# Dividing the softmax probabilities by their sums on GpSimd ahead of the transposes, with a third score buffer

## The edit

The exponentials stay f32, in place in the score buffer. VectorE takes 1/sum of each unit (before: of each pair), and GpSimd multiplies the 128x1536 exponentials by it into the bf16 buffer that the DMA transposes (`probabilities`). `spread`, `reciprocals`, `split` and `gates` go, with the identity; `finish` multiplies the output of `values` with the gate itself. A score buffer is free once GpSimd has read it, and there are three. `values` comes two units later in the loop, so four of the sixteen (before: three) lie behind it, among the output projection's tiles.

```diff
 GATE_ROW = {"gm": 0, "gp": 4, "gc": 6}
-W_CONV, W_SQ, W_PX, W_CKV, W_KR, W_RS, W_ROPE, W_ALL = 0, 3088, 5648, 6672, 8720, 9744, 11792, 12816
+W_CONV, W_SQ, W_PX, W_CKV, W_KR, W_RS, W_ROPE, W_ALL = 0, 3088, 5648, 6672, 8720, 9744, 11792, 13328
 def win_slot(l, li):
...
         lowest = sb("lowest", (128, 4), F32)
         sums = sb("sums", (128, 4), F32)
         rec = sb("rec", (128, 4), F32)
-        rhi = sb("rhi", (128, 4), BF)
-        rlo = sb("rlo", (128, 4), BF)
         vtok = hT[:, :, :].rearrange("p a b -> p (a b)")[:, 0:6144]
         cqT = [work[:, W_CONV + i * 1024:W_CONV + (i + 1) * 1024] for i in range(3)]
...
         rs = [work[:, W_RS + i * 1024:W_RS + (i + 1) * 1024] for i in range(2)]
         ropeA, ropeB = work[0:64, W_ROPE:W_ROPE + 512], work[0:64, W_ROPE + 512:W_ROPE + 1024]
-        ssb = [work[:, i * 1536:(i + 1) * 1536] for i in range(2)]
+        ssb = [work[:, o:o + 1536] for o in (0, 1536, W_ROPE)]
         prob = [work[:, W_SQ + i * 768:W_SQ + (i + 1) * 768].bitcast(BF) for i in range(4)]
         prob.append(hT[:, :, :].rearrange("p a b -> p (a b)")[:, 6144:7680])
         probT = [work[:, W_CKV + i * 1536:W_CKV + (i + 1) * 1536].bitcast(BF).rearrange("p (k q) -> p k q", k=12)
                  for i in range(3)]
-        recT = [work[:, W_ROPE + i * 256:W_ROPE + (i + 1) * 256] for i in range(2)]
-        gateR = [work[:, W_ROPE + 512 + i * 256:W_ROPE + 512 + (i + 1) * 256] for i in range(2)]
         sqx = [work[:, W_SQ:W_SQ + 2048].bitcast(BF).rearrange("p (a b) -> p a b", a=8), mixT[:, :, 0:512]]
         mscale = [work[:, o + i * 512:o + (i + 1) * 512].bitcast(BF) for o, n in ((W_CONV, 6), (W_PX, 2)) for i in range(n)]
...
                                    start=False, stop=True)
                 ins.then_inc(sig("pe_s", ("S", l, u)), 1)
-            def spread(l, p):
-
-                b, free = banks.take(("O", l, p), bank=6 + p % 2)
-                for s, v in at("pe", free, ("rlo", l, p), "poolconst"):
-                    e.wait_ge(s, v)
-                for t in range(2):
-                    c = (2 * p + t) % 4
-                    out = psG[b][:, 256 + t * 128:256 + (t + 1) * 128]
-                    e.matmul(out, rhi[:, c:c + 1].broadcast_to([128, 128]), ident[:, :], start=True, stop=False)
-                    ins = e.matmul(out, rlo[:, c:c + 1].broadcast_to([128, 128]), ident[:, :], start=False, stop=True)
-                ins.then_inc(sig("pe_r", ("R", l, p)), 1)
-
             def values(l, p):
                 _, h, _ = unit(2 * p)
+                b, free = banks.take(("O", l, p), bank=6 + p % 2)
                 for kt in range(12):
-                    for s, v in at("pe", ("v out", l, kt), ("PT", l, 2 * p), ("PT", l, 2 * p + 1), ("recT", l, p)):
-                        e.wait_ge(s, v)
-                    ins = e.matmul(psG[6 + p % 2][:, 0:256], vtok[:, kt * 512 + h * 128:kt * 512 + (h + 1) * 128],
+                    for s, v in at("pe", free, ("v out", l, kt), ("PT", l, 2 * p), ("PT", l, 2 * p + 1)):
+                        e.wait_ge(s, v)
+                    ins = e.matmul(psG[b][:, 0:256], vtok[:, kt * 512 + h * 128:kt * 512 + (h + 1) * 128],
                                    probT[p % 3][:, kt, :], start=(kt == 0), stop=(kt == 11))
                 ins.then_inc(sig("pe_o", ("Ofull", l, p)), 1)
...
                     for i in {2: (0, 1), 3: (2, 3), 4: (4, 5), 5: (6,)}.get(s, ()):
                         ramp_piece(l, i)
-                    if s >= 6 and s % 2 == 0:
-                        values(l, (s - 6) // 2)
-                    if s >= 5 and s % 2 == 1:
-                        spread(l, (s - 5) // 2)
+                    if s >= 8 and s % 2 == 0:
+                        values(l, (s - 8) // 2)
                 banks.turn = 0
                 wout(l, 0, 0, 6)
+                values(l, 12)
+                wout(l, 0, 1, 6)
                 values(l, 13)
-                spread(l, 14)
-                wout(l, 0, 1, 6)
                 wout(l, 0, 2, 6)
+                wout(l, 0, 3, 6)
                 values(l, 14)
-                spread(l, 15)
-                wout(l, 0, 3, 6)
                 wout(l, 0, 4, 6)
                 wout(l, 0, 5, 6)
                 values(l, 15)
...
             def exps(l, u):
-                for s, v in at("act", ("Sc", l, u), ("PT", l, u - 5) if u > 4 else ("win used", l, 5),
-                               ("rec", l, (u - 4) // 2) if u > 3 else ("rec", l - 1, 15) if l else None,
-                               ("pool", l, 1, 1), ("qr", l, 3, 1), ("st", l, 0)):
-                    e.wait_ge(s, v)
-                e.activation(out=prob[u % 5], in_=ssb[u % 2], func=AF.Exp, scale=-1.0, bias=lowest[:, u % 4:u % 4 + 1],
+                for s, v in at("act", ("Sc", l, u), ("rec", l, u - 4) if u > 3 else ("rec", l - 1, u + 28) if l else None):
+                    e.wait_ge(s, v)
+                e.activation(out=ssb[u % 3], in_=ssb[u % 3], func=AF.Exp, scale=-1.0, bias=lowest[:, u % 4:u % 4 + 1],
                              accum_out=sums[:, u % 4:u % 4 + 1]).then_inc(sig("a_exp", ("exp", l, u)), 1)
-
-            def reciprocals(l, p):
-
-                for s, v in at("act", ("R", l, p), ("gateR", l, p - 2) if p > 1 else ("qr out", l, 3, 1)):
-                    e.wait_ge(s, v)
-                e.activation(out=recT[p % 2], in_=psG[6 + p % 2][:, 256:512],
-                             func=AF.Copy).then_inc(sig("a_r", ("recT", l, p)), 1)
             def attention(l):
                 e.activation(out=warm[:], in_=epsT[:], func=AF.Exp).then_inc(sig("a_warm", "warm"), 1)
                 for u in range(NU):
                     exps(l, u)
-                    if u >= 3 and u % 2 == 1 and u < NU - 1:
-                        reciprocals(l, (u - 3) // 2)
-                reciprocals(l, 14)
-                for c in range(2):
-                    square(l + 1, c, 0)
-                reciprocals(l, 15)
-                for c in range(2, 8):
+                for c in range(8):
                     square(l + 1, c, 0)
                 if l + 1 < DEPTH:
                     rstd(("st", l + 1, 0), 0, D, rs[0], ("x", l + 1), ("Ofull", l, 14))
...
                 ps = psG[banks.of[tile]]
                 if kind == "cq":
-                    for s, v in at("dve", ("exp", l - 1, NU - 1) if l else None):
+                    for s, v in at("dve", ("prob", l - 1, NU - 1) if l else None):
                         e.wait_ge(s, v)
                     e.tensor_copy(out=cqT[idx][:, hsl(half)], in_=ps).then_inc(
                         sig("d_win", ("free", tile), ("cq out", l, idx, half) if l else ("cq raw", idx, half)), 1)
...
             def scores_out(l, u):
-                for s, v in at("dve", ("S", l, u), ("exp", l, u - 2) if u > 1 else ("conv", l, 1),
-                               ("conv", l, 0)):
-                    e.wait_ge(s, v)
-                e.tensor_scalar(out=ssb[u % 2], in0=psS[u % 2][:, :], scalar1=1.0, scalar2=None, op0=ALU.mult,
+                for s, v in at("dve", ("S", l, u), ("prob", l, u - 3) if u > 2 else ("conv", l, 1), ("conv", l, 0),
+                               ("qr out", l, 3, 1)):
+                    e.wait_ge(s, v)
+                e.tensor_scalar(out=ssb[u % 3], in0=psS[u % 2][:, :], scalar1=1.0, scalar2=None, op0=ALU.mult,
                                 op1=ALU.min, accum_out=lowest[:, u % 4:u % 4 + 1]).then_inc(
                     sig("d_sc", ("Sc", l, u), *[("free", ("S", l, u, c)) for c in range(3)]), 1)
-            def reciprocal(l, p):
-                c = (2 * p) % 4
-                for s, v in at("dve", ("exp", l, 2 * p + 1), ("rlo", l, p - 2) if p > 1 else ("rlo", l - 1, p + 14) if l else None):
-                    e.wait_ge(s, v)
-                e.reciprocal(out=rec[:, c:c + 2], in_=sums[:, c:c + 2]).then_inc(sig("d_rec", ("rec", l, p)), 1)
+            def reciprocal(l, u):
+                c = u % 4
+                for s, v in at("dve", ("exp", l, u), ("prob", l, u - 4) if u > 3 else ("prob", l - 1, u + 28) if l else None):
+                    e.wait_ge(s, v)
+                e.reciprocal(out=rec[:, c:c + 1], in_=sums[:, c:c + 1]).then_inc(sig("d_rec", ("rec", l, u)), 1)
             def finish(l, p):
                 half, h, t = unit(2 * p)
                 cols = slice(t * 128, t * 128 + 256)
                 made = [("mix", l, h, half)] if p % 2 else []
-                for s, v in at("dve", ("Ofull", l, p), ("gateR", l, p)):
-                    e.wait_ge(s, v)
-                e.tensor_tensor(out=mixT[:, h, cols], in0=psG[6 + p % 2][:, 0:256], in1=gateR[p % 2],
+                for s, v in at("dve", ("Ofull", l, p), ("gate", l, h, half)):
+                    e.wait_ge(s, v)
+                e.tensor_tensor(out=mixT[:, h, cols], in0=psG[6 + p % 2][:, 0:256], in1=mixT[:, h, cols],
                                 op=ALU.mult).then_inc(sig("d_fin", ("free", ("O", l, p)), *made), 1)
             def residual(l, half, oc):
...
```

(68 more changed lines are left out.)

## The computation

```python
def one(args):
    qn, qr = args
    s = (jnp.einsum('bqhd,bkhd->bhqk', qn, k_nope)
         + jnp.einsum('bqhr,bkr->bhqk', qr, k_rope)).astype(jnp.float32) * ATTN_SCALE
    p = jax.nn.softmax(s, axis=-1).astype(v.dtype)
    return jnp.einsum('bhqk,bkhd->bqhd', p, v)
...
mixed = jnp.concatenate([jax.nn.silu(g_mla) * attn,
                         jax.nn.silu(g_pool) * pool,
                         jax.nn.silu(g_conv) * conv], axis=-1)
y = x + gate[:, None] * (mixed @ w_out)
```

## Baseline

| | before |
|---|---|
| median of 3 runs | 470.78 us (469.97 to 470.81) |
| the profiled execution's own time | 469.74 us |
| its span on the slowest core (core 6) | 468.1 us |
| spans of the 8 cores | 465.7 to 468.1 us, granted TensorE clock 0.979 to 0.985 |
| busy: PE (TensorE), DVE (VectorE), ACT (ScalarE), POOL (GpSimd) | 427.6 us (91%), 317.6 us (68%), 247.3 us (53%), 99.5 us (21%) |

### Profiler output for the unedited kernel

How to read it: one execution, slowest core, us unless ns; L and a number is a source line. 1 busy time by engine, 2 the same in 40 slices (tenths; PEclk the granted TensorE clock), 3 DMA queues, 4 the chain that set the end, 5 groups by cost and what they waited for, 6 DMA issues and landing times.

```text
span 468.1 us, 9174 instructions; the slowest of 8 cores (465.7 to 468.1 us)
## 1 busy us (share of the span) xinstructions
PE 427.6 (91%) x2947; PEld 235.4 (50%) x2996; DVE 317.6 (68%) x515; ACT 247.3 (53%) x385; POOL 99.5 (21%) x198
## 2 busy tenths in 40 slices
PE   0659989999999999999999899999999999999992
PEld 0224455645454566565554344644444556665581
DVE  1348407958766899986437617558776999985486
ACT  0810039441328888886336967131328878885452
POOL 0640020531614122224202000000504222221000
PEclk9979989999999999999999999999999999999997
DMA  6999999999499899999858964255381999999036
GB/s 204 222 166 172 173 186 163 161 189 152 84 152 166 143 176 214 168 184 179 140 91 151 149 128 91 35 145 82 59 153 25 189 191 178 196 172 159 1 129 232
DMA packets 118751, 69.66 MB, mean 149 GB/s; under 512 B 104220, under 2 KB 106908, under 8 KB 117040
## 3 DMA queue, kind: packets, MB, share of 16 engines
q0 software_dynamic: 11760, 32.29, 43.5%
q1 hardware_dynamic: 106512, 36.73, 39.9%
q10 hardware_dynamic: 432, 0.04, 0.1%
HBM read 69.35 MB, written 6.82 MB: 163 GB/s over the span
## 4 chain that ended last, share of the span: by engine, by line
PE 73%; DMA 14%; DVE 4%; issue 3%; ACT 3%; POOL 2%; SPq 1%; DVEq 0%; ACTq 0%; POOLq 0%
PE psS L479 17%; PE psO L628 9%; DMA ring<-w_in 9%; PE psS L641 8%; PE psS L607 7%; PE psS L602 7%; PE psO L479 4%; PE psS L557 3%; DMA xT_s<-xT 2%; DMA work<-work 2%; PE psS L523 2%; PE psS L335 2%; PE psS L549 2%; PE psO L509 1%; PE psS L509 1%
## 5 line engine op out<-in xcount | busy, mean ns | idle before, releaser
L1184 DVE TENSOR_SCALAR_CACHE_REDUCE work<-psS 128x1536 f32<-128x1536 f32 x64 | 111.9, 1755 | 17.2 <-ACT work L849 7.2
L479 PE MATMUL psS<-hT,ring 128*128 128x512 bf16 x430 | 102.2, 382 | 2.1 <-ACT hT L769 1.2
L849 ACT ACTIVATE work<-work,lowest 128x1536 bf16<-128x1536 f32 x52 | 81.4, 1567 | 2.9 <-DVE work L1184 2.6
L607 PE MATMUL psS<-krall,qrT 68*128 68x512 bf16 x192 | 72.9, 379 | 1.3 <-issue 0.5
L602 PE MATMUL psS<-knT,qnT 128*128 128x512 bf16 x176 | 66.7, 379 | 2.2 <-DVE work L1184 2.1
L479 PEld LDWEIGHTS psS<-hT,ring 128*128 128x128 bf16 x440 | 42.4, 98 | 51.9 <-issue 4.6
L628 PE MATMUL psO<-work,hT 128*128 128x256 bf16 x384 | 47.1, 272 | 0.8 <-DMA work<-work 0.7
L628 PEld LDWEIGHTS psO<-work,hT 128*128 128x128 bf16 x384 | 37.1, 97 | 13.3 <-issue 3.1
L641 PE MATMUL psS<-mixT,ring 128*128 128x512 bf16 x170 | 39.0, 379 | 0.4
L1430 POOL TENSOR_TENSOR work<-work,mixT 128x256 f32<-128x256 f32 x32 | 21.5, 671 | 76.7 <-ACT work L856 76.7
L806 ACT ACTIVATE mixT<-psS,bias 128x512 bf16<-128x512 f32 x13 | 8.5, 689 | 49.4 <-DVE bias L947 40.7
(11 more groups left out here) (198 smaller groups left out, 669.1 us busy)
## 6 DMA issues: line engine op xcount, KB each, us to landing
ring<-w_in POOLq DMA_DIRECT2D x9, 1024.0 KB, 13.5
work<-w_mod POOLq DMA_DIRECT2D x27, 256.0 KB, 9.4
xT_s<-xT SPq DMA_DIRECT2D x8, 512.0 KB, 11.3
ring<-w_out POOLq DMA_DIRECT2D x4, 1024.0 KB, 10.8
mslot<-w_mod POOLq DMA_DIRECT2D x13, 256.0 KB, 12.0
ring<-w_in POOLq DMA_DIRECT2D x4, 512.0 KB, 11.9
ckvT_out<-work SPq DMA_DIRECT2D x4, 512.0 KB, 5.3
yT<-xT_s SPq DMA_DIRECT2D x4, 512.0 KB, 2.9
```

The costliest lines, as they stand in the source:

```text
L479: ins = e.matmul(psG[b], slot[:, k * w + off:k * w + off + 128], hT[:, k, hsl(half)], start=(k == 0), stop=(k == 7))
L607: ins = e.matmul(psG[b], qrT[h][0:68, t * 128:(t + 1) * 128], krall[0:68, c * 512:(c + 1) * 512], start=False, stop=True)
L849: e.activation(out=prob[u % 5], in_=ssb[u % 2], func=AF.Exp, scale=-1.0, bias=lowest[:, u % 4:u % 4 + 1], accum_out=sums[:, u % 4:u % 4 + ...
L1184: e.tensor_scalar(out=ssb[u % 2], in0=psS[u % 2][:, :], scalar1=1.0, scalar2=None, op0=ALU.mult, op1=ALU.min, accum_out=lowest[:, u % 4:u ...
```

## On the chip

The kernel now needs 28.0% more time.

The changed kernel takes 602.82 us (median of 4 runs, from 602.33 us) against 470.79 us before in the same session: a ratio of 1.280, with a 95% interval of 1.2775 to 1.282. It is 132.0 us slower, outside the range that was given (463.5 to 492.0 us), and slower also than the strongest way to the other side that was named (554 us). The profiled execution's span on its slowest core (core 3) is 600.1 us. One of the four executions, at 634.95 us, was in a slower state, with a lower granted clock on the cores of one die, and such executions count in no ratio.

A forecast was written before the change was run, and what follows sets the result against it. It took TensorE as the loop's bound before and VectorE after: 2 to 3 us saved per layer, 0.7 us per layer back behind the loop, 2 to 5 us off in sum, so 467.0 us, 8 in 10 between 463.5 and 492.

The forecast's parts named there:

- the strongest way to the other side that was named: Loop over units: one-input multiply costs as much per element as two-input, 3.4 us, GpSimd bounds, about 554 us; slower overall: 0.35.
- the estimate of GpSimd's multiply: GpSimd, 64 times: one-input multiply at about half the two-input 2.18 ns an element, 1.5 to 1.8 us.
- `values` moved behind the loops: Behind each layer's loop: one `values` (1.3 us) comes where two `spread` (0.6 us) go, 0.7 us back per layer.
- TensorE set the pace before: Loop over units before the change: TensorE is the bound, busy 9.95 of 10 us, a pair taking 4.24 us.
- VectorE would set it at 2.0 to 2.05 us a unit: Loop after the change: VectorE's copies, `finish` and reciprocals take 4.0 us a pair; a unit falls from 2.12 to 2.0-2.05 us.
- the 2 to 5 us off: Whole kernel: loop gains less the `values` cost behind the loops sum to 2 to 5 us off, about 467 us.
- 2 to 3 us a layer: Loops: the faster unit, over some 26 units of each layer, saves 2 to 3 us per layer.
- The rule of three buffers: Score buffers in the loop: held 4.3 us beside the multiply; three at 2.0 us a unit bear a multiply of about 1.7 us.
- 4.24 less 0.31: TensorE in the loop: a pair's 4.24 us less the removed `spread`, 0.31 us, leaves about 3.92 us.

## Review

### Why the prediction was wrong

**The main cause.** The change puts a multiply of 128x1536 by a per-partition scalar on GpSimd, once per unit (one head and 128 queries), and that instruction takes 4.147 us there, where a unit had taken 2.13 us. Each unit then takes 4.145 us in both layers, but for the first of each, which come faster until the three buffers are full: 118.8 us of the 132.0 us of span that were lost lie in the two loops, and 12.8 us more in the stretches behind the loops, where GpSimd finishes last (12.3 us after the first layer's last score copy began) and TensorE stands 9.2 us for the transposes that come after it. With that one instruction replaced by a two-input multiply of 2.743 us for the same product, the complete kernel took 512.0 us, 90.8 us less, and 64 times the difference of the two durations is 89.9 us.

**The step that failed** is the estimate of GpSimd's multiply: "with one input I estimate about half" of a two-input multiply's 2.18 ns an element, 1.5 to 1.8 us. Measured, it is 2.52 ns an element (from 1.241 us for 384 columns to 4.147 us for 1,536, in kernels that multiply that many), more than the two-input one and 2.3 to 2.8 times the estimate. That fewer inputs are cheaper was taken from no row. It holds for the cast (1.46 us for the same 1,536), and not for a multiply with a scalar, whether the scalar is a constant (4.08 us) or in memory, whether the data are f32 or bf16 (4.16 us each).

The Trainium skill's page GPSIMD Engine Reference, section 3.1 (Elementwise), would have led to a like estimate: it puts two inputs at about 2.6 cycles an element, for they share a read port, and a body of one or two operations at 1.03 cycles an element. The cast (0.95 ns an element) agrees with the order of the two; the multiply by a scalar (2.52 ns) does not, and the measurement decides.

**The named way to the other side** (GpSimd the bound, at the two-input cost of 3.4 us and 554 us) had the right mechanism with too small a price. Put into the prediction's own sum, 4.15 us a unit in place of 2.12 gives 470.8 + 64 x 2.03 = 601 us, or 602 with the 1.4 us that it charges for `values` moved behind the loops; measured were 602.8.

**What the rest of the sum was worth.** That TensorE set the pace before, and that without the matmuls that spread 1/sum VectorE would set it at 2.0 to 2.05 us a unit, held once the loop was running: with GpSimd multiplying only 384 of 1,536 columns (1.24 us) the units came 2.05 us apart, against 2.13 before, with VectorE busy 9.56 of 10 us. That `values` moved behind the loop costs 0.7 us a layer is in keeping with that kernel when the second layer's loads are held back as well: the two stretches after the loops were 1.0 and 0.5 us longer than before. But no run shows the 2 to 5 us off: it took 474.3 us, 3.2 us over the kernel before. From the ninth unit on its loops gained 0.9 and 1.6 us, where the prediction had 2 to 3 us a layer; its first eight units lost 4.0 us in both layers together, where memsets that the change does not have stand in GpSimd's queue. What a fast multiply would have given without them stays open; less the 1.5 us behind the loops, an estimate from these numbers is 1 us faster than before.

**The rule of three buffers** ("bear a multiply of about 1.7 us") was too hopeful. With 768 columns multiplied (2.20 us, 496.7 us in all) the units came 2.36 us apart and not 2.17, because a unit's reciprocal stands behind the next unit's score copy in VectorE's queue, and that copy waits for GpSimd. Two of the prediction's sums are off by a rounding that changes nothing: 4.24 less 0.31 is 3.93 and not 3.92, and by its own rule a multiply of 1.8 us makes 2.03 us a unit and not 2.05.

**One step was missing.** The multiplication with the gates on GpSimd, which the change takes away, also kept most of the second layer's loads behind the last transposes. With the multiply cut to 1.24 us and nothing holding the loads, TensorE waited 16.8 us for a transpose and the kernel took 490.0 us; with the loads held until those transposes had landed it took 474.3. In the changed kernel as it stands this is no separate cost: the same hold left it at 603.4 us.

### What to carry to other kernels

Before work goes to an engine that is idle 79% of the time, price the very operation there, at its size: an estimate from another operation's row on the same engine was off by a factor of more than two. A unit's pace is set by the slowest engine per unit, so idle share says nothing as long as one instruction can outlast the unit. And when an instruction is taken off a queue that also issues loads, look at what it kept back.

### What the runs showed of the hardware that was not expected

- On GpSimd a multiply by a scalar costs more than the same product with a second input: 4.15 us for 128x1536 against 2.74 us with the reciprocal broadcast along the row, and 1.46 us for a cast. The two-input multiply with a broadcast input costs 1.79 ns an element, with two full f32 inputs 2.18 or more (2.35 us for 1,024).
- With six loads of 2.25 MB in all issued behind the last two transposes, the slowest transpose of the kernel that multiplies 384 columns landed after 25.8 us, where the median is 4.1; with the loads held, TensorE no longer waited there. The same loads behind the last transposes left the slowest at 10.2 us with 768 columns and at 7.3 us in the changed kernel, so how much it costs varies; what sets that was not tried.
- The granted TensorE clock has two levels, 2.4 GHz (1.00) and 1.2 GHz (0.50). Before, it was 1.00 from 160 to 210 us, with TensorE busy at least 9.70 of each 10 us. In the changed kernel, which waits for GpSimd, TensorE was busy 6.55 of 10 us from 150 to 160 us, and the clock was 0.50 from 160 to 170 us and 0.68, a mean of both levels, from 170 to 180 us; a 128x512 score matmul took 0.45 us on average over both loops against 0.38. It cost nothing in the loops, since GpSimd ran without a gap. Behind the first loop it did: after TensorE had stood 6.06 us for a transpose, the last `values` took 2.72 us against 1.47.
